# A decoder layer with 32 experts: the last two sets of experts interleaved, the last down weights loaded and used by halves of the columns

**Profiler page.** The page is one execution under the profiler, slowest core; times in us unless marked ns, Lnnn a source line. Parts: engine busy times, 40 slices in busy tenths (PEclk is TensorE's granted clock), DMA queues, the critical chain, the costliest instruction groups (busy, mean ns, idle before and its releaser), DMA issues.

```text
span 710.7 us, 10112 instructions
## 1 busy us (share of the span) xinstructions
PE 567.7 (80%) x4286; PEld 287.5 (40%) x4286; DVE 226.1 (32%) x434; ACT 108.5 (15%) x189; POOL 19.4 (3%) x59
## 2 busy tenths in 40 slices
PE   3999999666888899968787678777786877769695
PEld 3888887454443644412323123231231412314231
DVE  6899778936952710100101001000010100101013
ACT  2332610125302401000100001000000000000003
POOL 2052000000000000000000000000000000000000
PEclk9999999897789899989998989899998989979999
DMA  8944040045102859999999999999999999999981
GB/s 333 410 183 178 2 179 31 2 172 243 60 1 79 344 228 423 421 420 422 420 421 421 421 422 421 421 420 422 420 422 421 421 421 421 421 421 421 421 371 66
DMA packets 32316, 223.31 MB, mean 314 GB/s; under 512 B 3600, under 2 KB 3728, under 8 KB 6288
## 3 DMA queue, kind: packets, MB, share of 16 engines
q1 hardware_dynamic: 32272, 222.65, 76.3%
HBM read 221.59 MB, written 1.05 MB: 313 GB/s over the span
## 4 chain that ended last, share of the span: by engine, by line
SPq 51%; PE 31%; DVE 9%; DMA 5%; ACT 2%; issue 2%; DVEq 0%
SPq L440 51%; PE banks L620 11%; DMA ring<-in_w_gate 4%; PE banks L837 4%; PE banks L987 3%; PE banks L991 3%; PE banks L741 1%; PE banks L954 1%; DMA ring<-in_w_in 1%; DVE spread L1506 1%; PE banks L819 1%; PE banks L962 1%; PE banks L682 1%; PE banks L932 0%; PE banks L732 0%
## 5 line engine op out<-in xcount | busy, mean ns | idle before, releaser
L987 PE MATMUL banks<-ring,spread 128*32 128x512 f32 (+1 forms) x1280 | 173.0, 692 | 67.1 <-issue 26.3
L987 PEld LDWEIGHTS banks<-ring,spread 128*32 128x32 f32 x1280 | 44.2, 124 | 194.2 <-issue 194.1
L987 PE MATMUL banks<-spread 128*32 128x512 f32 (+1 forms) x640 | 77.4, 628 | 23.2 <-DMA spread<-in_w_down 17.4
L1772 DVE TENSOR_TENSOR spread<-kept_hq,spread 128x256 f32<-128x256 f32 x23 | 9.7, 421 | 239.8 <-PE banks L987 218.7
L620 PE MATMUL banks<-xs,ring 128*128 128x256 f32 x320 | 71.8, 381 | 0.0
L620 PEld LDWEIGHTS banks<-xs,ring 128*128 128x128 f32 x320 | 60.1, 190 | 10.5 <-issue 2.6
L1811 DVE TENSOR_TENSOR spread<-banks,spread 128x512 f32<-128x512 f32 x11 | 11.6, 1055 | 133.5 <-PE banks L987 123.9
L987 PEld LDWEIGHTS banks<-spread 128*32 128x32 f32 x640 | 21.1, 114 | 72.4 <-issue 72.4
L962 PE MATMUL banks<-spread,lxp 128*128 128x512 f32 x88 | 40.7, 605 | 1.2 <-ACT spread L1267 1.2
L1256 ACT COPY spread<-banks 128x512 f32<-128x512 f32 x22 | 12.9, 586 | 167.9 <-PE banks L954 167.9
L954 PE MATMUL banks<-spread,sml 128*128 128x128 f32 x176 | 36.1, 288 | 2.0 <-DVE spread L1772 2.0
(11 more groups left out here) (405 smaller groups left out, 537.3 us busy)
## 6 DMA issues: line engine op xcount, KB each, us to landing
ring<-in_w_gate SPq DMA_DIRECT2D x64, 1024.0 KB, 26.5
ring<-in_w_up SPq DMA_DIRECT2D x64, 1024.0 KB, 26.4
spread<-in_w_down SPq DMA_DIRECT2D x64, 1024.0 KB, 26.3
ring<-in_w_in SPq DMA_DIRECT2D x11, 1024.0 KB, 18.3
spread<-in_w_out SPq DMA_DIRECT2D x1, 4096.0 KB, 14.0
xs<-in_xT SPq DMA_DIRECT2D x2, 512.0 KB, 4.9
xs<-in_x SPq DMA_DIRECT2D x1, 1024.0 KB, 5.3
out<-xs SPq DMA_DIRECT2D x4, 256.0 KB, 2.0
```

The source lines that it names most:

```text
L987: m_ = mm(out_bank[rows, :], lhs[:, c, rows], wt, start=c == 0, stop=c == last, tile_position=(0, TILE * k))
L1772: return tt(dst.rearrange("p b (x s) -> p b x s", x=4), iota32.unsqueeze(1).unsqueeze(1).broadcast_to([P, TB, 4, TILE]), rt[:, 128:224].re ...
```

**Timings so far.**

- time, median of 3 runs: 713.33 us (711.57 to 714.18)
- the profiled execution: its own time, its span: 712.57 us, 710.7 us
- mean granted TensorE clock: 0.919
- busy: TensorE, VectorE, ScalarE: 80%, 32%, 15%
- HBM read: 221.59 MB, 313 GB/s over the span
- 37th and 38th of 40 slices: DMA: 421 GB/s
- chain of waits, by engine: DMA issue (SPq) 51%, PE 31%, VectorE 9%, DMA 5%
- gate and up loads, issue to landing: 26.5 and 26.4 us per MB piece

**Reference program.**

```python
# 256 tokens, D_MODEL = 1024, 32 experts of width 512, 2 chosen per token
def hier_moe(h, coarse_w, coarse_b, fine_w, fine_b, w_gate, w_up, w_down):
    ...
    y = jnp.zeros_like(xt)
    for e in range(N_EXPERTS):
        he = jax.nn.silu(xt @ w_gate[e]) * (xt @ w_up[e])
        y = y + combine[:, e:e + 1] * (he @ w_down[e])
    return y.reshape(B, T, D)

h = h + hier_moe(rms_norm(h, norm2_w[l]), ...)
return rms_norm(h, final_norm_w)        # all float32
```

**Modification.**

- TensorE works on the last set's gate and up products and its transposes right after the transposes of the set before it, ahead of that set's down products. The last set's hidden values and one-hot matrix go to places of their own.
- SyncE issues the last set's gate and up weights ahead of the down weights of the set before it.
- The last set's down weights come by halves of the output columns, into the places that the last set's gate units had; the first half in one group, the second in two.
- TensorE multiplies one half of the columns, scatters it, then the other half and its scatter. VectorE adds, and ScalarE squares, in that order of halves.

```diff
@@ -403,6 +404,9 @@
         PW = spread[:, 3840:4096].rearrange("p (b s) -> p b s", b=TB)
         PWT = lxp[:, :, :].rearrange("p b t -> p (b t)")[:, 0:256]
         junk = w(0, 2)
+        hT_end = w(8).rearrange("p (c s) -> p c s", c=FC)
+        PWT_end = w(9)[:, 0:256]
+        LAST = SETS - 1
 
         def unit_home(n):
             u = n % 6
@@ -420,6 +424,7 @@
         wg_d = w_gate.rearrange("e (p c) f -> e p (c f)", p=P)
         wu_d = w_up.rearrange("e (p c) f -> e p (c f)", p=P)
         wd_d = w_down.rearrange("e (p c) d -> e p (c d)", p=P)
+        wd_rows = w_down.rearrange("e (p c) d -> e p c d", p=P)
 
         block = ctx.enter_context(nc.Block())
 
@@ -469,9 +474,16 @@
             load_piece(RING + 1, 1)
             sp.wait_ge(logit_mm, 2)
             load_piece(RING + 1, 2)
-            for n in range(6, UNITS):
+            for n in (*range(6, 6 * LAST - 2), *range(6 * LAST, 6 * LAST + 4), 6 * LAST - 2, 6 * LAST - 1):
                 sp.wait_ge(unit_used[n % 6], n // 6)
                 load_unit(n)
+            for half in range(2):
+                n = 6 * LAST + half
+                sp.wait_ge(unit_used[half], SETS)
+                for c, arrives in (((0, 4), unit_full[0]),) if half == 0 else (((0, 2), unit_full[1]), ((2, 4), end_full)):
+                    for j, k in enumerate(members(LAST)):
+                        sp.dma_start(piece_cols(n, j, c[0] * 512, c[1] * 512).rearrange("p (c d) -> p c d", d=512),
+                                     wd_rows[expert(k), :, c[0]:c[1], half * 512:(half + 1) * 512]).then_inc(arrives, 16)
             sp.wait_ge(routed, 2)
             flag = sp.value_load(flag_i[0:1, 0:1], min_val=0, max_val=1)
             with sp.If(flag > 0):
@@ -956,13 +968,16 @@
                     if c % 4 == 3:
                         i.then_inc(gath_mm, 1)
 
-            def scatter(last=False):
+            def scatter():
                 for tb in range(TB):
                     for n in range(2):
-                        i = mm(ps[2 * tb + n], PWT[:, tb * P:(tb + 1) * P], Yb[:, n * 512:(n + 1) * 512],
-                               start=False, stop=False, skip_group_check=True)
-                        if last:
-                            i.then_inc(y_mm, 1)
+                        mm(ps[2 * tb + n], PWT[:, tb * P:(tb + 1) * P], Yb[:, n * 512:(n + 1) * 512],
+                           start=False, stop=False, skip_group_check=True)
+
+            def scatter_end(n):
+                for tb in range(TB):
+                    mm(ps[2 * tb + n], PWT_end[:, tb * P:(tb + 1) * P], Yb[:, n * 512:(n + 1) * 512],
+                       start=False, stop=False, skip_group_check=True).then_inc(y_mm, 1)
 
             pe.wait_ge(p_ready, 1)
             pe.wait_ge(x2c_kept, 2)
@@ -991,21 +1006,16 @@
                                     m_ = mm(out_bank[rows, :], lhs[:, c, rows], piece_cols(n, k, a, a + 512), start=c == 0, stop=c == last)
                     m_.then_inc(unit_used[u], 1)
 
-            def experts(t):
-                steps = pe.value_load(step_i[:, t:t + 1], min_val=0, max_val=2 * PIECE) if t < TRIPLES else None
+            def gates(t, steps):
                 pe.wait_ge(ht_k, t + 1)
                 products(gB, t, 0, steps)
-                if t:
-                    pe.wait_ge(y_k, t * 2 + 2)
-                    pe.wait_ge(pwt_k, t + 1)
-                    scatter()
-                if t == 0:
-                    pe.wait_ge(routed, 2)
-                products(uB, t, 2, steps)
-                if t < SETS - 1:
-                    pe.wait_ge(p_ready, t + 2)
-                    gather()
-
+
+            def scatter_set(t):
+                pe.wait_ge(y_k, t * 2 + 4)
+                pe.wait_ge(pwt_k, t + 2)
+                scatter()
+
+            def hidden(t):
                 pe.wait_ge(h_k, t + 1)
                 for c in range(FC):
                     m_ = pe.transpose(gB[:, c * P:(c + 1) * P], hb_c[:, c, :], ident[:, :])
@@ -1014,17 +1024,45 @@
                 for tb in range(TB):
                     m_ = pe.transpose(uB[:, tb * P:(tb + 1) * P], PW[:, tb, :], ident[:, :])
                 m_.then_inc(pwt_mm, 1)
+
+            def experts(t):
+                steps = pe.value_load(step_i[:, t:t + 1], min_val=0, max_val=2 * PIECE)
+                gates(t, steps)
+                if t:
+                    scatter_set(t - 1)
+                else:
+                    pe.wait_ge(routed, 2)
+                products(uB, t, 2, steps)
+                pe.wait_ge(p_ready, t + 2)
+                gather()
+                hidden(t)
+                if t == LAST - 1:
+                    gates(LAST, None)
+                    pe.wait_ge(pwt_k, LAST + 1)
+                    products(uB, LAST, 2, None)
+                    hidden(LAST)
                 pe.wait_ge(ht_k, t + 2)
-                if t < SETS - 1:
-                    pe.wait_ge(xg_kept, t * 2 + 4)
+                pe.wait_ge(xg_kept, t * 2 + 4)
                 products((d0, d1), t, 4, steps)
 
             pe.wait_ge(routed, 1)
-            for t in range(SETS):
+            for t in range(LAST):
                 experts(t)
-            pe.wait_ge(y_k, 2 * SETS + 2)
-            pe.wait_ge(pwt_k, SETS + 1)
-            scatter(last=True)
+            scatter_set(LAST - 1)
+            pe.wait_ge(ht_k, LAST + 2)
+            for half in range(2):
+                n = 6 * LAST + half
+                pe.wait_ge(unit_full[half], arrived(n) + 32)
+                for c in range(FC):
+                    if half and c == 2:
+                        pe.wait_ge(end_full, 32)
+                    for k in range(2):
+                        rows = slice(2 * TILE * k, 2 * TILE * k + 2 * TILE)
+                        m_ = mm((d0, d1)[half][rows, :], hT_end[:, c, rows], piece_cols(n, k, c * 512, (c + 1) * 512), start=c == 0, stop=c == FC - 1)
+                m_.then_inc(unit_used[4 + half], 1)
+                pe.wait_ge(pwt_k, LAST + 2)
+                pe.wait_ge(y_k, 2 * LAST + 3 + half)
+                scatter_end(half)
 
 
             flag = pe.value_load(flag_i[0:1, 0:1], min_val=0, max_val=1)
@@ -1257,36 +1295,51 @@
 
             keep_xg(0)
 
-            def experts(t, last=False):
+            def silu(t):
                 act.wait_ge(gate_done, t + 1)
                 A.activation(sg, ps[4], ACT.Silu).then_inc(silu_k, 1)
-                if not last:
-                    keep_xg(t + 1)
+
+            def keep_y(t):
                 act.wait_ge(down_done, t + 1)
                 A.copy(Yb[:, 0:512], ps[6]).then_inc(y_k, 1)
                 A.copy(Yb[:, 512:1024], ps[7]).then_inc(y_k, 1)
 
-            with act.Fori(0, SETS - 1) as t:
-                experts(t)
-            experts(SETS - 1, last=True)
+            with act.Fori(0, LAST - 1) as t:
+                silu(t)
+                keep_xg(t + 1)
+                keep_y(t)
+            silu(LAST - 1)
+            keep_xg(LAST)
+            act.wait_ge(h_k, LAST)
+            silu(LAST)
             tables(LOG_EXP)
-
+            keep_y(LAST - 1)
+            act.wait_ge(unit_used[4], SETS)
+            A.copy(Yb[:, 0:512], ps[6]).then_inc(y_k, 1)
+            act.wait_ge(unit_used[5], SETS)
+            A.copy(Yb[:, 512:1024], ps[7]).then_inc(y_k, 1)
             flag = act.value_load(flag_i[0:1, 0:1], min_val=0, max_val=1)
 
-            def row_rstd(tb, waits):
+            def row_half(tb, n):
+                link(A.activation(junk[:, n * 512:(n + 1) * 512], hN[:, tb, n * 512:(n + 1) * 512], ACT.Square, accum_out=col[:, 12 + 4 * n + tb:13 + 4 * n + tb]))
+
+            def row_first(tb):
+                first = col[:, 12 + tb:13 + tb]
+                link(A.activation(first, first, ACT.Identity, scale=1.0 / D_MODEL, bias=cst[:, 0:1]))
+
+            def row_rstd(tb):
                 first, second, r = col[:, 12 + tb:13 + tb], col[:, 16 + tb:17 + tb], col[:, 14 + tb:15 + tb]
-                if waits:
-                    act.wait_ge(ysum, 2 * tb + 1)
-                link(A.activation(junk[:, 0:512], hN[:, tb, 0:512], ACT.Square, accum_out=first))
-                link(A.activation(first, first, ACT.Identity, scale=1.0 / D_MODEL, bias=cst[:, 0:1]))
-                if waits:
-                    act.wait_ge(ysum, 2 * tb + 2)
-                link(A.activation(junk[:, 512:1024], hN[:, tb, 512:1024], ACT.Square, accum_out=second))
                 link(A.activation(r, second, ACT.Ln, bias=first, scale=1.0 / D_MODEL))
                 A.activation(r, r, ACT.Exp, scale=-0.5).then_inc(fin_rstd, 1)
 
             for tb in range(TB):
-                row_rstd(tb, True)
+                act.wait_ge(ysum, tb + 1)
+                row_half(tb, 0)
+                row_first(tb)
+            for tb in range(TB):
+                act.wait_ge(ysum, tb + 3)
+                row_half(tb, 1)
+                row_rstd(tb)
             with act.If(flag > 0):
                 tables(SIN_TANH)
```

(26 more changed lines are left out.)

**Forecast.** Loads were taken to bound the late expert stage, with TensorE waiting for weights. 713.33 us before, plus 1.7 net for a later last half scatter and shorter tail, plus 1.5 for low clock, gave about 716.5 us, range 713.0 to 719.5.

**Outcome.** Change in run time: +0.3%.

The changed kernel took 714.84 us (median of 20 runs, 713.54 to 716.97); the kernel before, timed beside it, 712.38 us. The ratio is 1.003 (95% interval 1.0021 to 1.0039), so the change costs 2.1 us (1.5 to 2.8); the two medians alone differ by 2.5 us. The spans of the profiled executions, 713.5 us against 710.7, differ by 2.8 us.

The account below looks back on a forecast made before the run.

Parts of the forecast that it names:

- a change within 0.5% as the likeliest case: Whole kernel: time within 0.5% of the kernel before, chance 0.51, against 0.44 for slower and 0.05 for faster.
- The down weights of the set before land at 684.8: Late expert stage: 8 MB of gate and up weights moved ahead make these loads end at 665.01 + 8 x 2.47 = 684.8.
- 18.9 us of serial work from there to the last half scatter: TensorE behind 684.8: down unit, copies, scatters and half products in a row; last half scatter starts at 703.7 against 700.08.
- A tail of 8.7 us from the last half scatter's start: Kernel's end: two adds and squares left instead of four, so about 8.7 us against 10.6.
- The first term: End of the kernel: last half scatter 3.6 us later, tail 1.9 us shorter, net +1.7 us.
- The low clock on the path, 1.5 us: Second down unit, after about 3.8 us idle: products take 6.06 instead of 3.64 us; 1.5 of these 2.4 us counted.
- Rows of 2 KB may be slower, with slack for it: Last down weights: first half lands at about 689.7, is wanted at 693.3, so 3.6 us to spare.

**Why the prediction was right, and which of its terms was not.**

The forecast was 716.5 us, within 713.0 to 719.5, slightly slower (+3.2 us), with a change within 0.5% as the likeliest case; measured were 714.84 us and +2.1 us (ratio 1.003, 1.0021 to 1.0039). Of the 1.7 us between 716.5 and 714.84, 0.95 us is the kernel before, which the forecast took at 713.33 us and which then measured 712.38. The direction and its main mechanism came true; one term did not.

**The main cause.** No byte and no product is removed. The interleaving puts 8 MB of the last set's gate and up weights ahead of the 6 MB of down weights of the set before it, while the DMA engines are full (share 1.0). TensorE's last wait for a load then stands behind 14 MB instead of 10 MB, 4 MB more at 2.47 us per MB. Counted from the start of the second up unit of the set before the last, which waits for its load at about 650 us in either kernel, that wait ended after 34.80 us instead of 24.65 us, 10.15 us later. Behind it TensorE's products and ScalarE's copies between them are one chain. The interleaving takes only 8.4 us out of this chain (25.2 us from the last wait to the last whole scatter before; 16.8 us, 683.92 to 700.73, with the interleaving alone, where the last down weights and the last scatter were left whole). With the interleaving alone the last down products started 1.65 us later than before by that count, and the kernel was slower at a ratio of 1.0023 (+1.6 us).

The second part is the halves: TensorE waits 0.78 us for ScalarE's copy behind each half's products, and the first half's scatter stands ahead of the second half's products. With the halves alone, the two sets in their old order, the ratio was 1.002 (+1.4 us), and from the last down products to the end it took 20.0 us instead of 18.9. With both products simply put ahead of both half scatters in the changed kernel the ratio was 1.0000, 2.1 us less than the changed kernel (1.1 to 3.2; 1.9 in the profiles). That is as much as the whole loss, but it does not make the interleaving free: the last down products still started 1.65 us late in that kernel, and the halves in this order save 0.75 us against the kernel before (18.1 us instead of 18.9 from there to the end).

**The down weights of the set before land at 684.8.** It was reckoned from the loads' pace of 2.47 us per MB. The trace has 685.0 us. In three variants with the same order of loads it was 683.9 to 684.2, but these executions were 0.7 to 1.1 us ahead of the changed kernel's already at 650 us; counted from there it was 34.8 us in all four.

**18.9 us of serial work from there to the last half scatter.** It was 19.2 us (685.00 to 704.20). The two copy waits were 0.78 us instead of 0.7, each half's products 3.65 instead of 3.55, and the first half scatter took 1.95 instead of 1.85.

**A tail of 8.7 us from the last half scatter's start.** It was 9.3 us. Left out was ScalarE's order: it copies the second half before it squares the first, so the squares whose operands were ready at 700.6 ran from 704.25 and delayed the next by 0.3 us. Another 0.2 us came behind the last scaling (2.66 us to the end instead of 2.47); the rest is not accounted for. The reason given for the shorter tail, two adds and squares left instead of four, does not hold either; only the scatter got shorter. Counted from the end of TensorE's last scatter it was 7.3 us (713.5 - 706.16), against 7.0 with the last scatter whole (711.4 - 704.40) and 6.9 before (710.7 - 703.78). The first term, forecast as 1.7 us, so was 2.8 us in the profiles: 0.2 from the landing, 0.3 from the chain and 0.6 from the tail came on top.

**The low clock on the path, 1.5 us: this step failed, the term was zero.** The prediction had the previous set's second down unit start after a gap of 3.8 us at a low clock. The clock was low, but one unit earlier: the first down unit, starting at 677.65 after a stretch in which TensorE was busy for 1.75 of 4.0 us, took 5.28 us instead of 3.64 at a granted clock of 0.57 (677 to 681 us). By taking longer it left only a 2.07 us gap, and the second unit ran at clock 1.00 in its 3.64 us. All three variants with this order of loads show the same (first unit 5.30 to 5.34 us, gap 2.0 to 2.1, second unit 3.64). The slow products cost nothing here, since TensorE still had to wait for the next load. That the gap was short is not shown to be why the second unit ran at full clock: in the kernel before, an earlier unit behind a gap of 2.05 us ran slowly,

```profile
588.91 5.33 PE L987 MATMUL banks<-ring,spread 128*32 x32 [2.05 <-DMA ring<-in_w_gate]
```

and from 588.9 to 590.9 us the granted clock was 0.51 there. In the changed kernel it was 0.50, the lower of two levels, from 677.6 to 681.0 us and 1.00 from 681.5 us on. The two levels are 1.2 and 2.4 GHz by the Trainium skill, "TensorE: Matmul & The Clock Gate", section "What's actually happening". Its section "HAM oscillation — how this bites in real kernels" describes how waits for loads let the clock fall, so that the next tile begins slowly. The trace agrees with that for the first unit, which began at 0.50; it does not for the second, which began at 1.00 behind a wait of 2.07 us for its load.

**Rows of 2 KB may be slower, with slack for it.** True on both counts. From 681 to 685 us, while the last down weights were on their way, the changed kernel with its 2 KB rows and the kernel that keeps the interleaving but loads the same weights whole, in rows of 8 KB, had

```profile
681.00:685.00 4.00, 1.93 (x21) 0.38 (x13) 0.00 (x0) 0.00 (x0) 0.00 (x0) 1.00 1.03 391
```

```profile
681.00:685.00 4.00, 1.99 (x24) 0.43 (x16) 0.00 (x0) 0.00 (x0) 0.00 (x0) 1.00 1.01 422
```

(the last two figures are the DMA share and GB/s). From 685.0 to 688.7 us the changed kernel moved 388 GB/s. The Trainium skill ("DMA: Bandwidth & Descriptors", section "Specifications") puts the least transfer for line rate at 512 B; here rows four times that long moved 7 to 8% less per second than rows of 8 KB, and the measurement decides. It cost no time: TensorE did not wait for these loads, and removing a scatter ahead of them showed them landing 3.0 us before the changed kernel needs them, where 3.6 was forecast.

So the total came out near in part by luck, because errors partly cancelled: 1.5 us for a clock that was not paid, against 1.1 us too little for the landing, the chain and its tail. The profiled executions put the loss at 2.8 us and the timed runs at 2.1 (1.5 to 2.8). The profile of the changed kernel is 0.7 to 1.1 us behind those of its variants already at 304 us, long before anything that was changed (304.35 us against 303.28 to 303.63 for the start of the same unit), so this lag is no effect of the change; where it comes from stays open.

**What to carry to other kernels.**

Where loads keep the DMA engines full (share 1.0 here in both orders), a new order only trades one piece for another; compare the moment of the last load that TensorE waits for, and the serial work behind it, before and after (here 10.15 us later for 8.4 us less work). When a result is split so that its tail overlaps, finish all products first and let the copy of the first part run under the second part's products: the other order, with a half scatter between the products and a wait of 0.78 us for each copy, cost 1.9 us more here. Count what a split saves in the tail from the end of TensorE's work and not from the start of its last scatter: here it saved nothing. Put the other engines' programs in the same order: work whose operands are ready must not stand behind a wait for something later (0.3 us here, squares ready at 700.6 us that ran from 704.25).

**What the runs showed of the hardware that was not expected.**

A drop of TensorE's clock ahead of a load that sets the pace cost nothing: in the four kernels with this order of loads the slow unit (5.28 to 5.34 us instead of 3.64) filled part of a gap that would otherwise have been 3.7 us, and the unit behind it, which is on the path, ran at full speed (3.64 us) behind the 2.0 to 2.1 us that were left. A gap of that length was followed by either clock: a unit behind 2.05 us took 5.33 us in the kernel before. DMA with 2 KB rows carried 388 to 391 GB/s at full engine share, against 421 to 422 with 8 KB rows.
